# Weights' low parts on VectorE in three stretches, and weight loads later in the convolution's queue

### What is the reference?

```python
# first block
h = rms_norm(x, norm1_g); q, k, v, g_ret, u, g_s5 = split(h @ w_in)
ret = retention(rotary(q), rotary(k), v, ret_gn_g) * silu(g_ret)
y = gelu(ssm(u)); ssm = y * sigmoid(y @ glu_w + glu_b) * silu(g_s5)
x = x + concat([ret, ssm]) @ w_out
x = x + cross_attention(rms_norm(x), rms_norm(mem)) @ xa_wo
x = rms_norm(x, norm_f_g)
# second block
p = rmsnorm(x) @ w_in_2          # split into the inputs of the four mixers
sgu   = gelu(u) * (tril(w_s) @ layernorm(gelu(v)) + b_s)      # chunks of 128 tokens
conv  = gate_b * causal_dwconv(gate_c * h, width 3)
delta = delta_rule(silu(causal_dwconv([q, k, v], width 4)), ...)
gla   = gated_linear_attention(...)
x = x + concat([sgu, conv, delta, gla]) @ w_out_2
x = x + (silu(gate) * up) @ w_down ; x = rmsnorm(x)
```

### Which lines change?

For 16 halves (out_s5's two blocks and out_ret's first during retention; `pch`'s second and third and `ptok`'s first block during the gating unit; `ptok`'s second and third during the convolution) VectorE makes the low part, at given places of its program, and GpSimd makes only the high part. In the convolution the sync queue's steps that load `ptok`'s second and third block yield times that are 4 greater: the third block's two halves now stand at 4.05, between the loads of the fourth and the fifth channel block, where they stood at 0.05, ahead of the third's.

```diff
+    def dve_low_part(dve, r):
+        b, half, width = halves[r][3], halves[r][4], halves[r][6]
+        ks = slice(4 * half, 4 * half + 4)
+        dve.wait_ge(*w_hi(r + 1))
+        nc.vector.tensor_tensor(W_LO[:, b % 2, ks, 0:width], RAW[:, r % 2, :, 0:width],
+                                W_HI[:, b % 2, ks, 0:width].bitcast(F32), ALU.subtract).then_inc(*w_split.by(1))
...
+    LATER_HALVES = tuple(r for name, n, m in (("out_s5", 0, 3), ("pch", 1, 2), ("ptok", 0, 3))
+                         for r in range(2 * (gemms[name].first_block + n), 2 * (gemms[name].first_block + n + m)))
+
+    def dve_split_later(dve, name, times, skip=0):
+        for n, time in enumerate(times):
+            yield time
+            r = 2 * gemms[name].first_block + skip + n
+            assert r in LATER_HALVES
+            if r - 1 not in LATER_HALVES:
+                dve.wait_ge(*w_split(r))
+            dve_low_part(dve, r)
...
             nc.gpsimd.tensor_scalar(hi, raw, 1.0, 1.0, ALU.mult, ALU.mult).then_inc(*w_hi.by(1))
-            if r in DVE_HALVES:
+            if r in DVE_HALVES or r in LATER_HALVES:
                 continue
-            if r < BOTH_HALVES:
+            if r < BOTH_HALVES or r - 1 in LATER_HALVES:
                 pool.wait_ge(*w_split(r))
...
-            together(sp_weights_steps(sp, 2 * gemms["out2"].first_block, gemms["ptok"].first_block), sp_conv(sp),
+            together(paced(sp_weights_steps(sp, 2 * gemms["out2"].first_block, gemms["ptok"].first_block), 4, 1), sp_conv(sp),
                      sp_short_conv(sp), sp_delta_first(sp), sp_gla_params(sp))
...
-            together(dve_glu(dve), dve_retention(dve, chain), dve_s5_operand(dve), dve_ret_operand(dve), dve_s5_sum(dve))
+            together(dve_glu(dve), dve_retention(dve, chain), dve_s5_operand(dve), dve_ret_operand(dve), dve_s5_sum(dve),
+                     dve_split_later(dve, "out_s5", (8.6, 9.15, 16.6, 17.15, 24.6, 25.15)))
...
-            alone(dve_sgu(dve, chain))
+            together(dve_split_later(dve, "pch", (0.6, 1.2, 8.6, 9.2, 16.6, 17.2), skip=2), dve_sgu(dve, chain))
             together(dve_conv(dve, chain), dve_short_conv(dve, chain), dve_delta_gates(dve, chain),
-                     dve_gla_gates(dve))
+                     dve_gla_gates(dve), dve_split_later(dve, "ptok", (2.0, 3.0, 8.8, 9.6), skip=2))
```

More of the change, by code:

```diff
@@ L403, in build @@
     BOTH_HALVES = 10
+    def dve_low_part(dve, r):
[4 more added lines that the diff above has]
+                                W_HI[:, b % 2, ks, 0:width].bitcast(F32), ALU.subtract).then_inc(*w_split.by(1))
     def dve_split_first(dve, times):
         for r, time in zip(DVE_HALVES, times):
-            b, half, width = halves[r][3], halves[r][4], halves[r][6]
-            ks = slice(4 * half, 4 * half + 4)
             yield time
[L410 to L413, removed]
+            dve_low_part(dve, r)
[8 more added lines that the diff above has]
+                dve.wait_ge(*w_split(r))
+            dve_low_part(dve, r)
     def pool_split(pool, first, end):
```

### What did one profiled run look like?

One profiled execution on the slowest core, in us unless ns is written; L12 is line 12 of the kernel. 1 busy time (PEld: TensorE's weight loads), 2 busy tenths in 40 slices (PEclk: granted clock), 3 DMA queues, 4 the chain that ended last, 5 costly groups with the idle time before them and its releaser, 6 DMA issues.

```text
span 2764.1 us, 36486 instructions
## 1 busy us (share of the span) xinstructions
PE 2569.1 (93%) x15202; PEld 2118.2 (77%) x15202; DVE 1177.1 (43%) x1948; ACT 568.0 (21%) x889; POOL 701.7 (25%) x323
## 2 busy tenths in 40 slices
PE   5699999999899899989999989877999999999998
PEld 5588888877677678877787777655878888888887
DVE  7691147852568543132512242565242222222223
ACT  4111112113212012131323324443120000000002
POOL 3594232330022122310412210001122233332230
PEclk9899999999999999999999999998999999999999
DMA  7446432324345470531142342113211111111101
GB/s 250 125 151 190 136 133 97 111 99 142 118 145 177 140 262 31 205 96 73 59 163 70 124 153 82 48 33 111 70 46 46 46 46 46 55 52 60 46 23 61
DMA packets 226900, 284.70 MB, mean 103 GB/s; under 512 B 31857, under 2 KB 144466, under 8 KB 226770
## 3 DMA queue, kind: packets, MB, share of 16 engines
q1 hardware_dynamic: 194514, 234.48, 26.1%
q10 hardware_dynamic: 32256, 48.35, 4.7%
HBM read 200.89 MB, written 81.89 MB: 102 GB/s over the span
## 4 chain that ended last, share of the span: by engine, by line
PE 80%; DVE 12%; ACT 3%; issue 2%; DMA 2%; POOL 1%; SPq 0%; ACTq 0%; DVEq 0%; POOLq 0%
PE PS L470 24%; PE PS L3019 17%; PE PS L473 15%; PE PS L3036 8%; PE PS L1252 2%; PE PS L647 1%; PE PS L1250 1%; PE PS L1808 1%; PE PS L1589 1%; PE PS L1788 1%; PE PS L1588 1%; DVE T L933 1%; DVE T L934 1%; DVE SGS L2935 1%; DVE XN L608 1%
## 5 line engine op out<-in xcount | busy, mean ns | idle before, releaser
L427 POOL TENSOR_SCALAR W_HI<-RAW 128x2048 fp32r<-128x2048 f32 (+1 forms) x66 | 132.6, 2010 | 1413.7 <-PE PS L470 547.1
L470 PE MATMUL PS<-W_HI,OP_HI 128*128 128x512 f32 (+1 forms) x1184 | 310.8, 407 | 17.8 <-issue 9.2
L470 PE MATMUL PS<-W_LO,OP_HI 128*128 128x512 f32 (+1 forms) x1184 | 289.6, 387 | 0.0
L470 PE MATMUL PS<-W_HI,OP_LO 128*128 128x512 f32 (+1 forms) x1184 | 286.3, 384 | 0.0
L433 POOL TENSOR_TENSOR W_LO<-RAW,W_HI 128x2048 fp32r<-128x2048 f32 (+1 forms) x59 | 273.3, 4633 | 43.6 <-DVE W_LO L411 38.9
L470 PEld LDWEIGHTS PS<-W_HI,OP_HI 128*128 128x128 f32 x1184 | 222.7, 197 | 65.9 <-issue 15.6
L470 PEld LDWEIGHTS PS<-W_LO,OP_HI 128*128 128x128 f32 x1184 | 222.4, 191 | 45.7
L470 PEld LDWEIGHTS PS<-W_HI,OP_LO 128*128 128x128 f32 x1184 | 219.0, 188 | 43.7
L473 PE MATMUL PS<-OP_HI,W_HI 128*128 128x512 f32 (+1 forms) x768 | 197.2, 401 | 11.2 <-DVE W_LO L411 6.8
L494 ACT ACTIVATE OST<-PS 128x512 f32<-128x512 f32 (+2 forms) x164 | 94.6, 577 | 518.5 <-PE PS L473 275.0
L3092 DVE TENSOR_TENSOR AB<-PS,GSB 128x512 f32<-128x512 f32 x44 | 30.4, 692 | 391.0 <-ACT GSB L3075 391.0
(11 more groups left out here) (445 smaller groups left out, 3555.7 us busy)
## 6 DMA issues: line engine op xcount, KB each, us to landing
RAW<-in_w_in SPq DMA_DIRECT2D x28, 1024.0 KB, 5.6
RAW<-in_w_gate_up SPq DMA_DIRECT2D x44, 512.0 KB, 4.6
RAW<-in_w_out SPq DMA_DIRECT2D x12, 1024.0 KB, 9.0
RAWD<-in_w_down SPq DMA_DIRECT2D x11, 1024.0 KB, 4.8
X<-x_d SPq DMA_DIRECT2D x4, 2048.0 KB, 9.3
x_d<-X SPq DMA_DIRECT2D x2, 4096.0 KB, 16.2
ptok_d<-OST ACTq DMA_DIRECT2D x24, 256.0 KB, 2.0
pch_d<-OST ACTq DMA_DIRECT2D x24, 256.0 KB, 2.0
```

Of the source, the lines that this page charges most:

```text
L427: nc.gpsimd.tensor_scalar(hi, raw, 1.0, 1.0, ALU.mult, ALU.mult).then_inc(*w_hi.by(1))
L470: ins = nc.tensor.matmul(PS[:, bank, 0:width], act_part[:, k, (g.tile0 + a) * P:(g.tile0 + a + 1) * P], w_part[:, slot, k, 0:width], start ...
```

### How fast was the old version?

| | |
|---|---|
| time, median of 3 | 2773.58 us |
| profiled execution: its own time, and its span | 2765.97 us, 2764.1 us |
| TensorE matmul busy, mean granted clock | 2569.1 us (93%), 0.966 |
| VectorE / ScalarE / GpSimd busy | 1177.1 / 568.0 / 701.7 us |
| GpSimd, a high part (L427) and a low part (L433), mean | 2010 ns, 4633 ns |
| VectorE, a low part in the first stage (L411), median of 7 | 2283 ns |
| chain that ended last: PE, DVE, ACT, DMA, POOL | 80, 12, 3, 2, 1% |
| 790 to 861.75 us (retention): PE busy, granted clock | 63.90 of 71.75 us, 0.95 |
| 861.75 to 943 us (retention) | 69.91 of 81.25 us, 0.94 |
| 1464 to 1519 us (gating unit) | 51.13 of 55.00 us, 0.94 |
| 1572 to 1614 us (convolution, first `ptok` block) | 31.40 of 42.00 us, 0.88 |

### Faster or slower?

Run time went down by 1.0%.

The kernel after took 2742.99 us, the median of 4 runs (2739.09 to 2751.55), beside 2772.15 us before (4 runs). The ratio is 0.9897, with a 95% interval of 0.9866 to 0.9928: 28.5 us faster, between 20 and 37. The forecast was 2757 us with a range of 2744 to 2769.

The account below looks back on a forecast made before the run. The prediction took TensorE to bound the three stretches touched. Convolution 11, retention 3 and gating unit 3 summed to 17 us off 2773.6, about 2757 us, range 2744 to 2769.

Parts of the forecast that it names:

- What bounds the stages: In the three stretches touched, TensorE is the bound, so a shorter weight split pays only where TensorE stood still for it.
- The convolution, forecast 11 us: Third channel block's load moved ahead of two weight loads: 9 us of TensorE wait and some 2 us of clock.
- The gating unit, forecast 3 us: GpSimd's low parts delay VectorE; of TensorE's 8.9 us of waits for normalized values, 3 us would go.
- Retention, forecast 3 us: Of TensorE's 19.2 us of waits for masked scores, 3 us would go; part is late transfers, VectorE's new waits give some back.
- The way to the other side, 2783 us: VectorE stands at unfreed high parts, retention slips 3 us at three blocks, convolution loses its gain; slower had chance 0.05.

### Why the prediction had the side right and the size wrong

Each half of a weight block is split into a high part, which GpSimd makes, and a low part, which is what the high part leaves of the weights. The change moves 16 low parts from GpSimd to VectorE and puts two weight loads later in the sync queue.

The main cause of the 28.5 us is the removal of a few short TensorE waits and, in the gating unit and the convolution, of the slow clock behind them: 11.9 us in the gating unit with its low parts alone moved, 11.6 in the convolution with the queue's order alone changed, and 6.4 in retention with its low parts alone moved. They sum to 29.9 us.

- **What bounds the stages: right.** The prediction held that only TensorE's stops count. GpSimd's busy time fell by 69 us and the span by 25.5, of which 20.9 is TensorE's idle time.
- **The convolution, forecast 11 us: right in the part made alone.** It named the load that stood in the sync queue behind two weight loads. With only the queue's order changed, the 8.87 us wait went and the kernel was 11.6 us faster. It held that VectorE's low parts would cost nothing on the path there. That missed: with them the transposes of the third channel block waited 2.18 us, and 0.33 in the kernel that had all of the change but these low parts. The stretch up to the stage's last split took 34.45 us with them and 31.16 without. So the whole change gained 7.2 us in this stretch of the profile, and not 10. The timed runs can't tell that difference.
- **The gating unit, forecast 3 us: this is the step that failed, by its size.** The mechanism was right: a low part on GpSimd stops VectorE's two-input operations. The term was 3 us, where 5.2 us of waiting could go, and it held nothing for the clock. Made alone this part gave 11.9 us (6 to 18). In the trace it is 10.2 us: 5.2 of idle time, since two waits of 2.94 and 3.15 us fell to 0.9 or nothing, and 5.0 of matmul time. Behind each of the two waits TensorE ran at half clock for some microseconds; eight matmuls behind the first took 3.76 us and not 2.09. The prediction had counted this for the convolution (2 us) and left it out here, though the profile before shows a granted clock of 0.94 for this stretch.
- **What makes the gating unit faster is where, not how long.** With every low part left on GpSimd and only two waits added there, so that it began to split a half block only after VectorE had normalized the third or the sixth chunk, the same stretches took 48.35 and 49.80 us, beside 48.31 and 49.81 with the change and 54.63 and 53.64 before. That kernel was 8.6 us faster (3 to 14).
- **Retention, forecast 3 us: too small by half.** Made alone it gave 6.4 us (3.6 to 9.4). TensorE's first wait for the masked scores, VectorE's product in retention, fell from 5.45 us to 1.22 and the second from 2.23 to 1.38. No run tells the missing collision from the shorter low part here. The two behind late loads, 4.4 and 7 us, stayed, as forecast. The term had the idle time too small: in the profiled run of the whole change 7.2 us of it went, but the clock took 2.3 back. After the 7.7 us wait it stayed at 0.50 for some 17 us, where before it was full again after about 4. The change doesn't decide that: with the low parts on VectorE in retention the stretch took 88.76 us at a clock of 0.85 in one profile and 81.95 us at 0.92 in another (the change without the convolution's low parts), and with them on GpSimd 81.37 us at 0.94 in one and 88.37 us at 0.85 in another (the kernel with only GpSimd's two waits). What decides it from run to run is open.
- **The way to the other side, 2783 us:** VectorE's fixed order did put it behind GpSimd's high parts, but in the three stages no TensorE wait grew from it except the 2.18 us in the convolution.
- **Range:** it was built as if 17 us were the middle. The terms of the gating unit and of retention were both too small, one for the clock and the waits, the other for the waits, and both on the same side.

The Trainium skill's page "SBUF — State Buffer", section "Who interferes with whom", says that a VectorE instruction with two SBUF inputs contends with a GpSimd instruction that reads SBUF, and that this contention is an exclusive lock. By that rule a 0.43 us product that begins just after a 4.55 us low part waits until the low part ends, and the trace agrees: it took 4.66 us.

### What carries over to other kernels?

A short wait of TensorE has to be priced with the matmuls behind it: in the gating unit waits of 2.94 and 3.15 us cost 3.4 and 1.6 us more in slow matmuls (50.76 and 49.56 us busy before, 47.40 and 47.94 after), while 0.9 us waits cost nothing more. Read the granted clock of the stretch, and not only the list of waits. When GpSimd and VectorE collide, first look for the one product that TensorE waits for: making GpSimd wait a few microseconds at two places shortened the gating unit's stretches as much as the whole change did, and no work had to change its engine. In a queue with one order, a load that waits for a slow producer belongs behind those that are needed sooner.

### What did the runs show of the hardware?

- Which VectorE operations GpSimd's two-input operation stops: a product of two SBUF tensors (0.43 us became 4.66, 0.69 became 4.92), and a tensor by two per-partition scalars (128x256: 0.41 us became 2.64; 128x1024: 0.75 became 3.22). Not stopped were batch statistics over one SBUF tensor (0.43 us beside a running low part) and a product with one input in PSUM, seen before the change, on the timeline:

```profile
794.79 4.84 POOL L433 TENSOR_TENSOR W_LO<-RAW,W_HI 128x2048 fp32r<-128x2048 f32 x1
795.17 1.21 DVE L1674 TENSOR_TENSOR SCR<-PS,RC 128x1024 f32<-128x1024 f32 x1
```

- GpSimd's one-input high part stops VectorE too: beside it VectorE's low part took 3.98 us and not 2.28. GpSimd is held up in turn: its high part of 1.9 us took 2.96 beside VectorE's products, and two in a row took 5.28. A low part of 128x2048 takes 4.6 us on GpSimd and 2.28 on VectorE.
- The clock returns at different times after nearly the same wait. Before the change, behind a wait of 7.10 us, it was 0.59 in the first 4 us and 1.00 in the next (the first two lines). Behind the 7.7 us wait in the changed kernel's profile it was still at half after 16 us of matmuls (the other four):

```profile
908.00:912.00 4.00, 4.00 (x18) 3.21 (x16) 1.24 (x2) 0.00 (x0) 0.00 (x0) 0.59 0.18 70
912.00:916.00 4.00, 4.00 (x21) 2.79 (x20) 0.00 (x0) 0.00 (x0) 0.00 (x0) 1.00 0.00 0
...
900.00:904.00 4.00, 4.00 (x16) 3.10 (x14) 1.23 (x1) 0.00 (x0) 0.00 (x0) 0.50 0.19 70
904.00:908.00 4.00, 4.00 (x12) 2.88 (x12) 0.00 (x0) 0.00 (x0) 0.00 (x0) 0.50 0.00 0
908.00:912.00 4.00, 4.00 (x13) 2.65 (x12) 0.00 (x0) 0.00 (x0) 0.00 (x0) 0.50 0.00 0
912.00:916.00 4.00, 4.00 (x22) 3.16 (x23) 1.29 (x2) 0.00 (x0) 0.00 (x0) 0.50 0.13 19
```
